# Weight copies set in front of the convolution's taps, low parts by VectorE alone, column parameters and gates later, head scores ahead of the first level

## The diff under test

A weight split for `qkv` or `qd` stands two products ahead of its own in the list, whatever that product is (before, only where that one was not split). GpSimd has no part in splits; VectorE makes the whole low part. The step `params` (two transposes of parameter rows and their copies) goes behind the first weight split. `gates`, `cumsum` and `cols` go later in the list. `d_scores` of head 0 and two transposes of mem go ahead of level 1, out of levels 1 and 2. One matmul of 512 columns (`warm`, 2) is added in front of the second routing step of layer 0.

```diff
--- before.py
+++ after.py
@@ -70,7 +70,8 @@
     out, before = [], []
     for s in steps:
         if is_split(s):
-            ahead = before[-2] if len(before) > 1 and not is_split(before[-2]) else before[-1]
+            early = s[0] in ("qkv", "qd") or (len(before) > 1 and not is_split(before[-2]))
+            ahead = before[-2] if len(before) > 1 and early else before[-1]
             out.insert(out.index(ahead), ("w_split", s))
         if s[0] in ("qkv", "qd", "kd", "vd", "xk", "xv", "xq", "sc_c", "sc_h", "sc_b", "y"):
             before.append(s)
@@ -122,17 +123,18 @@
 
     a = [("ident",)] + transposed("xT") + [("masks",)] + x_split("x", 0)
 
-    a += [("qkv_first",), ("qkv_second",), ("params",), ("qkv", 0, 0), ("qkv", 0, 1), ("silu", 0, 0), ("qkv", 1, 0), ("silu", 0, 1), ("qkv", 1, 1),
-          ("ba",), ("silu", 1, 0), ("gates",), ("qkv", 2, 0), ("silu", 1, 1), ("qkv", 2, 1), ("cumsum",), ("silu", 2, 0), ("qd", 0),
-          ("silu", 2, 1), ("levels", 0), ("sumsq",), ("cols",), ("qd", 1), ("levels", 1), ("vd", 0), ("levels", 2),
+    a += [("qkv_first",), ("qkv_second",), ("qkv", 0, 0), ("qkv", 0, 1), ("silu", 0, 0), ("qkv", 1, 0), ("silu", 0, 1), ("qkv", 1, 1),
+          ("ba",), ("silu", 1, 0), ("qkv", 2, 0), ("silu", 1, 1), ("qkv", 2, 1), ("silu", 2, 0), ("qd", 0),
+          ("silu", 2, 1), ("levels", 0), ("gates",), ("sumsq",), ("qd", 1), ("levels", 1), ("cumsum",), ("cols",), ("vd", 0), ("levels", 2),
           ("vd", 1), ("levels", 3), ("kd", 0), ("kd", 1)]
     a += [("rowg", t) for t in range(2)] + [("rowh", t) for t in range(2)]
     a += [("gram", t) for t in range(2)] + [("qk", t) for t in range(2)]
     a += [("blk", 0, t) for t in range(2)]
     a += [("ktok",)] + [("vtok", t) for t in range(2)] + [("inv0", t) for t in range(2)]
     memT = transposed("memT")
-    heads = [[("d_scores", 0)],
-             [("d_probs", 0), ("d_scores", 1)] + memT[0:2],
+    a += [("d_scores", 0)] + memT[0:2]
+    heads = [[],
+             [("d_probs", 0), ("d_scores", 1)],
              [("d_pT", 0), ("d_probs", 1), ("d_scores", 2)] + memT[2:4],
              [("d_pT", 1), ("d_probs", 2), ("d_scores", 3), ("d_pv", 0)],
              [("d_pT", 2), ("d_probs", 3), ("d_scores", 4)],
@@ -152,7 +154,7 @@
     y = projected(0, 0)
     a += y[:1] + x_split("mem", 0) + y[1:] + ln[:6] + kv[:-1] + ln[6:] + kv[-1:] + x_split("xq", 0) + cross(0)
 
-    a += projected_normed(0, 1, ("xk", 1, 0)) + [("route", 0, 1), ("gain_scale", 0), ("route_soft", 0), ("xk", 1, 1),
+    a += projected_normed(0, 1, ("xk", 1, 0)) + [("warm", 2), ("route", 0, 1), ("gain_scale", 0), ("route_soft", 0), ("xk", 1, 1),
                                                  ("route_top", 0), ("weights", 0), ("place", 0)]
 
 
@@ -167,7 +169,9 @@
 
 
     c = [(kind, 1, 2, t) for kind in ("ln_stats", "ln_rstd") for t in range(2)] + [("last", t) for t in range(2)]
-    return with_weight_splits(a), with_weight_splits(b), c
+    a = with_weight_splits(a)
+    a.insert(a.index(("w_split", ("qkv", 0, 1))) + 1, ("params",))
+    return a, with_weight_splits(b), c
 
 
 
@@ -188,8 +192,6 @@
 
 
 def takes(step):
-    if step[0] == "w_split" and step[1][0] == "qkv":
-        return (ACT, DVE, POOL)
     if step[0] in ("xT", "memT", "hT"):
         return (PE, ACT) if step[-1] == 0 else (PE, DVE)
     if step == ("qkv", 0, 0):
@@ -836,13 +838,6 @@
                         v = sq[:, 2 * i:2 * i + 2, :]
                         ins = nc.gpsimd.tensor_tensor(v, qkv[:, 2 * i:2 * i + 2, :], qkv[:, 2 * i:2 * i + 2, :], ALU.mult)
                     done(ins)
-                elif kind == "w_split":
-
-                    pool.wait_ge(*at(ACT, step))
-                    n, w, low = split_cols(step[1])
-                    k = slice(KD // 2, KD)
-                    done(nc.gpsimd.tensor_tensor(low[:, k, :], w[:, k, :],
-                                                 w_high[split_no[step[1]] % 2][:, k, :].bitcast(F32), ALU.subtract))
                 elif kind == "blk":
                     _, k, t = step
 
@@ -1613,8 +1608,7 @@
                         dve.wait_ge(*at(ACT, step))
                         i = split_no[step[1]]
                         n, w, low = split_cols(step[1])
-                        k = slice(0, KD // 2 if POOL in takes(step) else KD)
-                        done(V.tensor_tensor(low[:, k, :], w[:, k, :], w_high[i % 2][:, k, :].bitcast(F32), ALU.subtract))
+                        done(V.tensor_tensor(low, w, w_high[i % 2].bitcast(F32), ALU.subtract))
                     elif kind == "xv":
                         _, l, half, c = step
                         c0 = half * BANK + c * T
@@ -2040,7 +2034,7 @@
                         done(transposes(b, [h[:, t, (4 * g + k) * P:(4 * g + k + 1) * P] for k in range(4)]))
                     elif kind == "warm":
 
-                        for k in range((2, 4)[step[1]]):
+                        for k in range((2, 4, 1)[step[1]]):
                             ins = M(b, ident[:], h[:, 0, 0:BANK], start=True, stop=True)
                         done(ins)
                     elif kind == "memT":
```

## The program it belongs to

```python
def mixer_ab(x, w_in, conv_w, a_log, dt_bias, norm_w, w_out):
    qkv, z, beta_in, a_in, qkv_d = jnp.split(x @ w_in, [...], axis=-1)
    qkv = jax.nn.silu(causal_dwconv(qkv, conv_w)).astype(f32)      # 4 taps
    ...
    beta = sigmoid(beta_in); g = -exp(a_log) * softplus(a_in + dt_bias)
    o = gated_delta_rule_chunked(q, k, v, g, beta)                  # per head, triangular solve
    o = o * lax.rsqrt(jnp.mean(o * o, -1, keepdims=True) + RMS_EPS) * norm_w
    o_a = o * silu(z)
    o_b = dilated_attention(qd, kd, vd)                             # 8 heads
    return jnp.concatenate([o_a, o_b], -1) @ w_out

def reference(x, mem, ...):
    h = x
    for layer in range(2):
        y = mixer_ab(h, ...) if layer % 2 == 0 else short_conv_mixer(h, ...)
        h = layer_norm(ALPHA * h + y, ...)
        y = memory_cross_attention(h, mem, ...)
        h = layer_norm(ALPHA * h + y, ...)
        y = grouped_moe(h, router_w, router_b, w_gate, w_up, w_down)  # 16 experts, top 2
        h = layer_norm(ALPHA * h + y, ...)
    return h
```

## The kernel as it stood

| | |
|---|---|
| time, median of 3 runs | 1028.5 us (1024.28 to 1030.23) |
| profiled execution | 1026.42 us, its span 1024.6 us |
| TensorE busy | 964.2 us (94%) |
| VectorE, ScalarE, GpSimd busy | 440.5 us, 266.4 us, 49.1 us |
| chain of work that ended last | PE 77%, DMA 9%, DVE 6%, ACT 3%, issue 3%, POOL 1% |
| granted TensorE clock, 30-40, 40-50, 50-60 us | 0.72, 0.84, 0.92 |
| the same, 36-40 us and 72-74 us | 0.50, 0.50 |
| high part by ScalarE (L1132) | 41 times, 1908 ns each |
| table load of ScalarE | 1.28 us |

### One profiled run, no edit

One profiled execution on the slowest core, in us unless ns is written; L12 is line 12 of the kernel. 1 busy time (PEld: TensorE's weight loads), 2 busy tenths in 40 slices (PEclk: granted clock), 3 DMA queues, 4 the chain that ended last, 5 costly groups with the idle time before them and its releaser, 6 DMA issues.

```text
span 1024.6 us, 13492 instructions
## 1 busy us (share of the span) xinstructions
PE 964.2 (94%) x5436; PEld 635.7 (62%) x5436; DVE 440.5 (43%) x777; ACT 266.4 (26%) x415; POOL 49.1 (5%) x56
## 2 busy tenths in 40 slices
PE   6899899999999899999997999999999899999984
PEld 6899896489975734343433799769955443434332
DVE  3565665445434433232321665655245332323216
ACT  3563437323411311111110434214312111111100
POOL 4230320000000000000000000000000000000000
PEclk9899999999999999999999999999998999999997
DMA  9934300544429299999999965408349599999991
GB/s 344 340 107 165 124 1 1 205 165 164 164 87 405 115 383 426 423 424 426 423 424 411 389 245 179 164 1 304 148 174 397 226 423 424 423 425 424 421 425 49
DMA packets 67497, 281.00 MB, mean 274 GB/s; under 512 B 6093, under 2 KB 6517, under 8 KB 42869
## 3 DMA queue, kind: packets, MB, share of 16 engines
q1 hardware_dynamic: 65200, 273.88, 67.5%
q10 hardware_dynamic: 2244, 6.38, 1.7%
HBM read 279.20 MB, written 1.05 MB: 274 GB/s over the span
## 4 chain that ended last, share of the span: by engine, by line
PE 77%; DMA 9%; DVE 6%; ACT 3%; issue 3%; POOL 1%; SPq 0%; DVEq 0%; ACTq 0%; POOLq 0%
PE ps L1752 39%; PE ps L1851 16%; PE ps L1860 10%; DMA ring<-in_moe_w_down 9%; PE ps L1758 3%; PE ps L1763 3%; PE ps L2202 2%; PE ps L2189 2%; DVE ring_low L1617 1%; DVE arena L1279 1%; ACT split L1132 1%; POOL ring_low L844 1%; PE ps L2044 1%; SPq L654 0%; DMA h<-in_x 0%
## 5 line engine op out<-in xcount | busy, mean ns | idle before, releaser
L1752 PE MATMUL ps<-split 128*128 128x256 f32 x1312 | 241.8, 287 | 6.8 <-POOL ring_low L844 4.6
L1752 PEld LDWEIGHTS ps<-split 128*128 128x128 f32 x1312 | 206.5, 193 | 8.8 <-issue 5.6
L1851 PE MATMUL ps<-ring,hT 128*64 128x512 f32 x640 | 169.4, 595 | 0.0
L1752 PE MATMUL ps<-split,ring_low 128*128 128x256 f32 x496 | 142.3, 287 | 0.0
L1860 PE MATMUL ps<-ring,arena 128*64 128x512 f32 x512 | 116.2, 603 | 9.0 <-DMA ring<-in_moe_w_down 7.2
L1851 PE MATMUL ps<-arena,hT 128*64 128x512 f32 x384 | 113.3, 597 | 5.1 <-issue 5.1
L1617 DVE TENSOR_TENSOR ring_low<-ring,split 128x2048 fp32r<-128x2048 f32 (+1 forms) x41 | 92.2, 2254 | 55.5 <-ACT split L1132 55.5
L1279 DVE TENSOR_TENSOR arena<-arena,ps 128x512 f32<-128x512 f32 x16 | 17.2, 1076 | 193.5 <-PE ps L1851 193.5
L1851 PEld LDWEIGHTS ps<-ring,hT 128*64 128x64 f32 x640 | 56.2, 138 | 70.3 <-issue 70.1
L1752 PEld LDWEIGHTS ps<-split,ring_low 128*128 128x128 f32 x496 | 96.5, 195 | 0.0
L1132 ACT ACTIVATE split<-ring 128x2048 fp32r<-128x2048 f32 x41 | 78.0, 1908 | 58.1 <-PE ps L1752 53.0
(11 more groups left out here) (272 smaller groups left out, 1145.3 us busy)
## 6 DMA issues: line engine op xcount, KB each, us to landing
ring<-in_moe_w_down SPq DMA_DIRECT2D x64, 1024.0 KB, 13.4
ring<-in_moe_w_up SPq DMA_DIRECT2D x48, 1024.0 KB, 15.5
ring<-in_moe_w_gate SPq DMA_DIRECT2D x32, 1024.0 KB, 11.0
arena<-in_moe_w_gate SPq DMA_DIRECT2D x32, 1024.0 KB, 16.2
ring<-in_xa_w_kv SPq DMA_DIRECT2D x8, 2048.0 KB, 8.7
arena<-in_moe_w_up SPq DMA_DIRECT2D x16, 1024.0 KB, 20.0
ring<-in_ab_w_in SPq DMA_DIRECT2D x6, 2048.0 KB, 16.0
ring<-in_sc_w_in SPq DMA_DIRECT2D x6, 2048.0 KB, 21.2
```

The source lines that it names most:

```text
L1752: ins = M(dst, a, b, start=i == 0, stop=i == len(pairs) - 1)
L1851: ins = M(b[r, :], xgT[:, k, o + j * SLOTS:o + (j + 1) * SLOTS], w[j][:, k, :], start=k == 0, stop=k == KD - 1)
```

## On the chip

New time over old: 0.9878, so faster.

| | before | after |
|---|---|---|
| time, median | 1026.39 us (4 runs, 1023.71 to 1030.23) | 1014.32 us (4 runs, 1011.48 to 1016.61) |
| ratio | | 0.9878, 95% interval 0.9852 to 0.9903 |
| profiled execution, its span | 1026.42 us, 1024.6 us | 1015.99 us, 1014.1 us |
| ScalarE's copy of the last `kd` product starts (end of the split products of this stage) | 102.02 us | 91.73 us |
| first product of the output projection | 162.76 us | 151.29 us |

The kernel became 1.2% faster, 10.0 to 15.2 us of 1026.4 by the interval. In the two traces 10.4 us of the span are gone, and 10.3 us of them already at 92 us.

The account below looks back on a forecast made before the run. TensorE was taken to set the pace until 102 us, running split products back to back. Terms -4.6 - 1.7 - 2.6 + 0.6 - 1.2 + 0.5 = -9.0 us gave 1019.5 us, range 1014 to 1025.5.

Parts of the forecast that it names:

- the clock's term: Input projections, product after the first gap: 8.56 us at granted clock 0.50 against 5.95 us undisturbed; 2.6 us should come back.
- the slow stretches behind the narrow products stay: Behind `ba` and the sums of squares in the input projections, the slow clock was to remain; no gain counted.
- Three gaps go: TensorE's input projections: two waits for GpSimd's half (2.9 and 1.7 us, together 4.6) and 1.7 us before the first product vanish.
- 2.6 us come back from the clock behind the first gap: Product after TensorE's first gap: 8.56 us against 5.95 us undisturbed; without the gap, 2.6 us should return.
- A new wait between the `vd` products: Columns' ScalarE work (1.28 us table load, exponentials) stands ahead of a copy between the two `vd` products: 0.6 us lost.
- Scores and transposes ahead of level 1: Head scores and two mem transposes fill the 2.1 us wait for the first level: 1.2 us gained, scores 0.65 us in chain.
- Warm matmul: The extra matmul before layer 0's second routing step costs at most 0.6 us; 0.5 us entered the sum.
- The other side: VectorE's queue misses the product's end three times, each gap slowing the clock for 5.5 us: 1036 us; slower by over 0.5%: 0.05.

## Looking back

### Why the prediction was right in its mechanism and too small in its sum

The prediction was 1019.5 us, 9 us less than the 1028.5 us that it started from; measured were 1014.3 us, a ratio of 0.9878 (0.9852 to 0.9903), 12.1 us less in the medians.

- **Main cause.** TensorE's gaps in the input projections, and the slow clock that went with them. From the parameter transposes to the last `kd` product (the end of the split products of this stage) the kernel took 83.2 us before and 73.2 us after, while the whole span fell by 10.4 us. Waits fell from 6.2 to 0.8 us. Time at 1.2 GHz fell from 13.6 to 3.4 us, at about 0.4 us lost for each microsecond (3.4 us of it cost 1.4 us where the same part of the program was measured with and without), which is 4.1 us. Together 9.5 of the 10.0 us.
- **The step that failed: the clock's term, 2.6 us, with "the slow stretches behind the narrow products stay".** Only the first gap's stretch was counted. In the profile after, the stretch behind `ba` (32 matmuls of 8 columns) was absent too, 3.4 us at 1.2 GHz, worth 1.4 us, and the one behind the sums of squares was there, so the term was 4.1 us in this stage. Over whole executions it was larger: the mean granted clock was 0.986 to 0.988 in the four of the change against 0.977 to 0.982 before. The difference of the middle values, 0.007, is 14 us less at 1.2 GHz, by an estimate at 0.4 us each 5.7 us. Part of that lies outside the stage, in the profiles too: leaving out the slow stretch in which each kernel ends, they have 30.7 us at 1.2 GHz before and 17.1 us after, and 10.2 of these 13.6 us are in the stage.
- **That part is not steady.** With the gates and column parameters put back and no wait at all in the stage, the clock was slow for 10.2 us; with GpSimd's half put back the stretch behind `ba` was there and the one behind the sums of squares was not. What decides it from run to run stays open; a single profile carries some 3 us of this chance.
- **Three gaps go** (4.6 us for GpSimd's halves, 1.7 us for the first product): right. The causes differ, though. With only the order of the copies undone, the first gap came back at 1.6 us and a new wait of 1.3 us stood at the sixth split product, and the time was 0.9932 of before; with only GpSimd's half put back it was 0.9913, and no `qkv` product from the second on waited. Most of it is the copy one product earlier: a GpSimd half of 3.44 us behind a copy of 1.9 us still fits into a product of 5.7 us. The half itself made the low part late, as it took 3.4 us beside VectorE's while VectorE alone makes the whole in 2.3 us; with late copies the first gap was 2.7 to 2.9 us with it and 1.6 us without. The second gap had one more cause: ScalarE's work for the gates stood ahead of that copy. With the gates moved and the splits as before it was gone as well.
- **The parameter step had to move for that.** With the two changes of the splits alone the first split product waited 2.7 us for a whole low part behind the parameter copies, and the kernel took 0.9944 of before; with everything else but the splits it took 0.9948. Neither half is worth the whole.
- **2.6 us come back from the clock behind the first gap**: right, 2.9 us; that product took 8.56 us before, and all products up to the sums of squares ran at full clock after, about 5.7 us each.
- **A new wait between the `vd` products, 0.6 us**: it was 0.8 us. With the gates and column parameters at their old places it was gone and the time was 0.9861, no worse than the change.
- **Scores and transposes ahead of level 1, 1.2 us**: 1.2 us. With them put back the distance to the output projection was 60.74 us against 59.56 us, and the time 0.9898 of before.
- **Warm matmul, 0.5 us in the sum**: no run shows a cost near that. From the output projection to the first one-hot of the experts the change took 188.56 us; the kernel with the splits alone, which has no such matmul, took 188.55 us and the kernel before 188.29 us, each with one slow stretch. It wasn't tried by itself.
- **The rest of the sum.** Waits (5.4 us), scores (1.2 us) and the clock over whole executions (5.7 us, the estimate above) make 12.3 us, against 12.1 us between the medians. The profiled span moved by 10.4 us: at the first one-hot the change was 11.2 us ahead, and lost 0.8 us in the first layer's experts. From that one-hot to the layer's last norm the eight profiles took between 221.3 and 225.4 us for the same work, with different clocks and loads, so this is no effect of the change that could be told from chance.
- **The other side** (VectorE misses a product's end three times, 1036 us) did not come: low part and taps are 5.36 us in a period of 5.70 us, with about 0.4 us to spare. In another order one such miss comes: in both kernels with the gates later and the copies late, the sixth product waited 1.3 us for a low part behind the taps.

The Trainium skill (GPSIMD Engine Reference, 4.1 Engine selection) puts GpSimd at about half of VectorE's speed for elementwise work with two inputs. The runs here agree at one end: 2.35 to 3.44 us for 128 x 1024 against 1.23 us for VectorE, 1.9 to 2.8 times.

### What to carry to other kernels

Where an engine must copy operands ahead of a product, place the copy at the moment its buffer comes free, in front of the work that empties the product before it: one product of slack hid even the slower engine (a half of 3.44 us), while the faster engine alone, with the copies late, left waits of 1.6 and 1.3 us. Then look what now stands ahead of that copy in each queue (here the parameter copies, 2.7 us). And price a gap of TensorE with the slow clock behind it, but read that from several executions, by their mean granted clock, as stretches of 3.4 us come and go without any wait: one profile here was the fastest of ten executions, another the slowest of six.

### What the runs showed of the hardware

The first products on plain weights (32 matmuls) took 7.14 us in four profiles and 8.8 to 9.2 us in the four others. The trace's record of full clock begins at 8.0 to 8.9 us in the first four and at 12.8 to 14.0 us in the others, and between 10 and 12 us TensorE worked on 11 matmuls in the first four and on 5 or 6 in the others. The windows view prints a granted clock of 1.00 for both there, so before that record begins it can't be relied on. These two rows are TensorE's timeline, of the splits alone and of the kernel before:

```profile
9.31 7.14 PE L1809 MATMUL ps<-hT,ring 128*128 128x256 f32 x32 [0.98 <-DVE hT L1400]
```

```profile
9.80 9.21 PE L1818 MATMUL ps<-hT,ring 128*128 128x256 f32 x32 [0.98 <-ACT split L1111]
```

That is 2 us of the start which no change of the program explains. The Trainium skill (TensorE: Matmul & The Clock Gate, Part 1) says that the number of cold matmuls at the start of one kernel differs from run to run; the traces agree, with 7.14 us and 8.8 to 9.2 us for the same matmuls.

A low part on GpSimd (128 x 1024) took 2.35 to 2.39 us in some instructions and 3.3 to 3.44 us in others of the same shape. The long ones are those beside which VectorE's half was started at about the same time, as in these two rows of the kernel before (VectorE, then GpSimd):

```profile
31.64 1.23 DVE L1617 TENSOR_TENSOR ring_low<-ring,split 128x1024 fp32r<-128x1024 f32 x1 [0.61 <-ACT split L1132]
```

```profile
31.68 3.39 POOL L844 TENSOR_TENSOR ring_low<-ring,split 128x1024 fp32r<-128x1024 f32 x1 [8.69 <-ACT split L1132]
```

The short ones had no such half beside them, or were already running when it started; then VectorE's half was the long one (GpSimd 2.39 us from 35.96, VectorE 2.78 us from 36.65). So with both started together the slower engine lost about 1 us, and the low part was ready later than by VectorE alone, which made the whole in 2.3 us. Why was not tried.
